# Eight buffers for x, the gate columns packed, gates and first projections interleaved per piece of x, and a new order of work

### What is the reference?

```python
def _gated_deltanet(x, w_in, conv_w, a_log, dt_bias, norm_g, w_out):
    qkv, z, beta_logit, a_logit = jnp.split(x @ w_in, [...], axis=-1)
    qkv = _causal_conv_silu(qkv, conv_w)
    q, k, v = jnp.split(qkv, ...)              # 8 heads of 128, chunks of 64
    beta = sigmoid(beta_logit)
    g = -jnp.exp(a_log) * softplus(a_logit + dt_bias)
    gc = jnp.cumsum(g, axis=-1)                # within a chunk
    # per chunk: a triangular solve, then a scan over chunks that carries a 128x128 state
    ...
    o = _rmsnorm(o, norm_g) * silu(z)
    return o @ w_out

for i in range(2):                             # i = 0: DeltaNet, i = 1: window attention
    y = mixer(i)(x, ...)
    x = _layernorm(DEEPNORM_ALPHA * x + y, ln_g[i], ln_b[i])
```

### What does the change do?

The pieces of x go to eight buffers instead of four, so all eight loads are issued at once. The 16 gate columns come as a packed array of their own. On TensorE each piece of x is followed by its 4 gate matmuls and 6 matmuls of group 0 (first half) or group 1 (second half). High and low parts of weight slice 0 are made before those of x, of slice 1 after the sixth piece. The turned gates and the two steps of decays move to groups 2 and 3; the high and low weight columns of the gates are summed by the turning matmul (`sel`) in place of two VectorE additions. The order of tiles, the values of `PRIORITY` (now up to four values for a queue, by its progress) and `START` are new, and the planner takes group 1 as free.

```diff
 TILE_ORDER = [(tile[0], int(tile[1])) for tile in (
-    "k0 k1 v0 q0 v1 q1 k2 v2 k3 q2 v3 k4 "
-    "k5 v4 k6 q3 v5 q4 k7 q5 v6 v7 q6 q7").split()]
+    "k0 k1 v0 q0 k2 v1 q1 v2 k3 v3 q2 k4 "
+    "v4 k5 k6 q3 q4 q5 v5 q6 k7 v6 v7 q7").split()]
...
-START, LATENCY = 31.0, (0.15, 0.22)
+START, LATENCY = 27.0, (0.15, 0.22)
...
 PRIORITY = {
-    "pe": ("scan1 0.001, scan0 -0.011, ...
+    "pe": ("scan1 -0.001/-0.016/-0.007/-0.01, scan0 -0.088/0.001/-0.014/-0.023, ...
...
-            add("pe", "mm", ("mm", g, q), 0.0 if g == 0 else 0.235 * STEP * part,
+            add("pe", "mm", ("mm", g, q), 0.0 if g < 2 else 0.235 * STEP * part,
...
-        x_raw = [flat8(k_dec[0]), flat8(k_dec[1]), flat8(v_tok[0]), flat8(v_tok[1])]
+        x_raw = [*(flat8(k_dec[i]) for i in range(KEY_RING)), flat8(v_tok[0]), flat8(v_tok[1]), kT[2][:, :], kT[3][:, :]]
...
             for n in range(NK):
                 b, j = n // 4, n % 4
-                if n >= 4:
-                    sp.wait_ge(S["s_xlo"], n - 3)
-                sp.dma_start(x_raw[n % 4].rearrange("p (k n) -> p k n", k=2),
-                             xt[:, 2 * j:2 * j + 2, HALF * b:HALF * (b + 1)]).then_inc(s_x[n % 4], 16)
+                sp.dma_start(x_raw[n].rearrange("p (k n) -> p k n", k=2),
+                             xt[:, 2 * j:2 * j + 2, HALF * b:HALF * (b + 1)]).then_inc(s_x[n], 16)
...
             pe.wait_ge(S["s_wglo"], 1)
-            input_gates(0)
-            for q in range(0, GROUP, STEP):
-                project(0, q)
-            input_gates(1)
-            for q in range(0, GROUP, STEP):
-                if q == 6:
...
-                project(1, q)
...
+            for n in range(NK):
+                b, j = n // 4, n % 4
+                pe.wait_ge(S["s_xlo"], n + 1)
+                for i in range(4):
+                    mm = pe.matmul(ps[0:32, 2 + b, :], wg[:, 2 * j + i // 2, :],
+                                   (act_hi, act_lo)[i % 2][b][:, 2 * j + i // 2, :], start=(j == 0 and i == 0), stop=(j == 3 and i == 3))
+                if j == 3:
+                    mm.then_inc(S["s_gates"], 1)
+                for q in range(2 * PASSES * j, 2 * PASSES * (j + 1), STEP):
+                    project(b, q)
+
+            def turned_gates():
+                pe.wait_ge(S["s_const"], 22)
+                pe.wait_ge(S["s_gev"], 2)
+                for c in range(NT):
+                    mm = pe.matmul(ps[:, 4, 2 * GH * c:2 * GH * (c + 1)], gates[:, c * P:(c + 1) * P], sel[0:32, :], start=True, stop=True)
+                mm.then_inc(S["s_gtr"], 1)
...
-            act.dma_start(wg_raw[:, :, :], wa_rows[:, :, GATE_COL:GATE_COL + 2 * GH]).then_inc(S["s_wg"], 16)
+            act.dma_start(wg_raw[:, :, :], w_gates).then_inc(S["s_wg"], 16)
             fetch_slice(act, 0)
...
+            fetch_slice(act, 1)
             act.wait_ge(S["s_wg"], 16)
             act.activation(wg[:, :, 0:2 * GH], wg_raw[:, :, :], ACT.Copy).then_inc(S["s_wghi"], 1)
-            for n in range(NK):
...
-                if n == 1:
-                    fetch_slice(act, 1)
-                if n == 3:
-                    high_slice(act, 0)
+            high_slice(act, 0)
...
+            for n in range(NK):
+                high_x(n)
+                if n == 3:
+                    fetch_slice(act, 2)
+                elif n == 5:
+                    high_slice(act, 1)
             gates_out(0)
...
             dve.tensor_tensor(wg[:, :, 2 * GH:4 * GH], wg_raw[:, :, :], wg[:, :, 0:2 * GH].bitcast(F32), ALU.subtract)\
                .then_inc(S["s_wglo"], 1)
+            low_slice(dve, 0)
             for n in range(NK):
```

More of the change, by code:

```diff
@@ L142 @@
 FIRST = 3
-START, LATENCY = 31.0, (0.15, 0.22)
+START, LATENCY = 27.0, (0.15, 0.22)
 LANDING = {"fetch": 4.5, "decays": 4.8, "gather": 3.9, "load": 3.0, "scatter": 2.3, "inverse": 3.2, "place": 2.8, "L": 0.35, "B": 0.35}
 PRIORITY = {
[9 rows of a table removed]
-    "pool": ("inv 4.494, norm 2.27, mask 4.575, factor 4.127, low 2.272"),
-    "sp": ("out 6, into -1.339, rows -2.844, late -1.003"),
[14 rows of a table added]
+    "pool": ("inv 4.969/3.496/4.251/3.769, norm 4.448, mask 3.767, factor 3.835, low 4.253"),
+    "sp": ("out 8/6.005/8/8, into 5.796/4.715/7.998/8, rows 6.56, late 7.74/7.67/7.731/7.67"),
 }
@@ L298, in steps_of_layers @@
                 for t in range(WT):
-                    add("act", "gate", ("zt", a, t), 0.6, ("pe", "Z", a, 15), a and ("dve", "zt", 0, t) or
+                    add("act", "gate", ("zt", a, t), 0.6, ("pe", "Z", a, 15), t and ("pe", "VT", GH - 1, 1), a and ("dve", "zt", 0, t) or
                         ("dve", "piece", NG - 1, CONV_K - 1))
@@ L394, in plan @@
     queues = steps_of_layers()
-    hold = {(eng, entry.split()[0]): float(entry.split()[1]) for eng, entries in PRIORITY.items() for entry in entries.split(", ")}
+    holds = {(eng, entry.split()[0]): [float(part) for part in entry.split()[1].split("/")]
+             for eng, entries in PRIORITY.items() for entry in entries.split(", ")}
     known = {step for queue in queues.values() for step, _, _ in queue}
@@ L404, in plan @@
             step, cost, after = queues[key][at[key]]
+            hold = holds[key][len(holds[key]) * at[key] // len(queues[key])]
             if any(d not in ends for d in after):
@@ L407, in plan @@
             ready = max([free.get(key[0], START)] + [ends[d] + LATENCY[key[0] == "pe"] + (LANDING.get(d[1], 0) if d[0] != "dve" and (d[0], d[1][0]) not in (("act", "L"), ("act", "B")) else 0) for d in after])
-            if best is None or (round(ready + hold[key], 3), rank) < best[0]:
-                best = (round(ready + hold[key], 3), rank), key, step, cost, ready
+            if best is None or (round(ready + hold, 3), rank) < best[0]:
+                best = (round(ready + hold, 3), rank), key, step, cost, ready
         if best is None:
@@ L434, in wait, with hybrid_trunk @@
         self.eng.wait_ge(self.sem, self.n)
-def hybrid_trunk(nc, xt, x_tok_in, w_tiles, wa, a_w_out, gate_bias, conv_in, a_norm_g, wb, b_w_out, b_sinks,
+def hybrid_trunk(nc, xt, x_tok_in, w_tiles, w_gates, wa, a_w_out, gate_bias, conv_in, a_norm_g, wb, b_w_out, b_sinks,
                  ln_g, ln_b, rope_cos, rope_sin, mask_in, out):
@@ L541, in hybrid_trunk @@
         rank1 = main_buf(st, "rank1", [P, 48])
+        sel = main_buf(st, "sel", [P, 2 * GH])
         powers = main_buf(st, "powers", [P, 2])
@@ L623, in hybrid_trunk @@
         S = {n: sem(n) for n in names}
-        s_x = [sem(f"s_x{i}") for i in range(4)]
+        s_x = [sem(f"s_x{i}") for i in range(NK)]
         s_wraw = [sem(f"s_wraw{i}") for i in range(LATE_RAW)]
@@ L763, in _ @@
                 b, j = n // 4, n % 4
-                if n >= 4:
-                    sp.wait_ge(S["s_xlo"], n - 3)
-                sp.dma_start(x_raw[n % 4].rearrange("p (k n) -> p k n", k=2),
-                             xt[:, 2 * j:2 * j + 2, HALF * b:HALF * (b + 1)]).then_inc(s_x[n % 4], 16)
-                if n == 3:
-                    sp.dma_start(convw[:, :, :], conv_in).then_inc(S["s_small"], 16)
-                    sp.dma_start(bias2[:, :, :], gate_bias.partition_broadcast(P)).then_inc(S["s_small"], 16)
-                    sp.dma_start(norm_g[:, :], a_norm_g.partition_broadcast(P)).then_inc(S["s_small"], 16)
+                sp.dma_start(x_raw[n].rearrange("p (k n) -> p k n", k=2),
+                             xt[:, 2 * j:2 * j + 2, HALF * b:HALF * (b + 1)]).then_inc(s_x[n], 16)
             sp.wait_ge(S["s_const"], 15)
@@ L893, in _ @@
             steps.next(pool.memset(xT[2][:, :, :], 0.0))
+            steps.next(pool.tensor_tensor(sel[0:32, :], ident[0:32, 0:2 * GH], ident[0:32, 2 * GH:4 * GH], ALU.add))
             inner = Link(pool, S["s_pool"])
@@ L956, in _ @@
         def _(pe):
[L957 to L964, removed]
             def project(g, q):
@@ L1010, in _ @@
-            g_all = sc["g"][:, :, :].rearrange("p h c -> p (h c)")
-            for q in range(0, GROUP, STEP):
[L1012 to L1022, removed]
+            for n in range(NK):
[8 more added lines that the diff above has]
+                    project(b, q)
@@ new lines, in turned_gates, with summed_decays @@
+            def turned_gates():
[4 more added lines that the diff above has]
+                mm.then_inc(S["s_gtr"], 1)
+            def summed_decays():
+                g_all = sc["g"][:, :, :].rearrange("p h c -> p (h c)")
+                pe.wait_ge(S["s_gd"], 3)
+                pe.matmul(ps[:, 4, 256:320], tri, g_all, start=True, stop=True)
+                pe.matmul(ps[:, 4, 320:384], tri[:, P - 1:P].broadcast_to([P, P]), g_all,
+                          start=True, stop=True).then_inc(S["s_gc"], 1)
@@ L1023, in _, with turned_decays @@
+            def turned_decays():
+                pe.wait_ge(S["s_gd"], 5)
+                pe.transpose(ps[0:64, 4, 384:512], sc["gc"][:, :, :].rearrange("p h c -> p (h c)"), ident[:, :])\
+                  .then_inc(S["s_gc"], 1)
```

(56 more changed lines are left out.)

### What does the profiler show before the change?

One profiled execution on the slowest core, in us unless ns is written; L12 is line 12 of the kernel. 1 busy time (PEld: TensorE's weight loads), 2 busy tenths in 40 slices (PEclk: granted clock), 3 DMA queues, 4 the chain that ended last, 5 costly groups with the idle time before them and its releaser, 6 DMA issues.

```text
span 487.0 us, 11157 instructions; the slowest of 8 cores (480.6 to 487.0 us)
## 1 busy us (share of the span) xinstructions
PE 449.3 (92%) x4225; PEld 370.9 (76%) x4225; DVE 370.5 (76%) x775; ACT 260.1 (53%) x711; POOL 180.4 (37%) x331
## 2 busy tenths in 40 slices
PE   1999999999999999999999999999797988788993
PEld 0578888778878788888888888898585866677882
DVE  2667799786887787878878887788586565879796
ACT  2665676454546455645663664455443253466762
POOL 5001158281532531540460730800000036987860
PEclk9999999999999999999999999999898799999998
DMA  7722244423442333115224433127446649545551
GB/s 215 252 71 96 90 145 135 119 59 80 93 110 64 101 68 97 40 40 151 68 64 122 90 109 77 49 53 225 139 133 215 125 112 219 181 137 173 171 175 44
DMA packets 57126, 57.33 MB, mean 118 GB/s; under 512 B 38064, under 2 KB 40688, under 8 KB 57072
## 3 DMA queue, kind: packets, MB, share of 16 engines
q1 hardware_dynamic: 48240, 31.90, 26.1%
q10 hardware_dynamic: 8832, 24.71, 15.8%
HBM read 52.76 MB, written 2.79 MB: 114 GB/s over the span
## 4 chain that ended last, share of the span: by engine, by line
PE 80%; DVE 9%; DMA 5%; ACT 3%; issue 2%; SPq 0%; DVEq 0%; ACTq 0%
PE ps L978 39%; PE ps L992 5%; PE ps L1141 3%; PE ps L1155 3%; PE ps L1050 3%; PE ps L1127 3%; PE ps L1181 3%; DMA w_raw<-in_wb 3%; DMA v_tok<-in_xt 2%; PE ps L1308 2%; PE ps L1226 2%; PE ps L1034 2%; PE ps L962 2%; PE ps L1288 1%; PE ps L1042 1%
## 5 line engine op out<-in xcount | busy, mean ns | idle before, releaser
L978 PE MATMUL ps<-act_hi,w_lo 128*128 128x512 f32 (+1 forms) x320 | 123.4, 386 | 0.0
L978 PE MATMUL ps<-act_lo,w_hi 128*128 128x512 f32 (+1 forms) x320 | 123.3, 385 | 0.0
L978 PE MATMUL ps<-act_hi,w_hi 128*128 128x512 f32 (+1 forms) x320 | 123.1, 385 | 0.0
L1613 DVE SCALAR_TENSOR_TENSOR conv<-xs,convw,conv 128x512 f32<-128x512 f32 (+1 forms) x120 | 84.6, 705 | 20.3 <-ACT xs L1407 18.0
L690 ACT ACTIVATE w_hi<-w_raw 128x512 fp32r<-128x512 f32 x132 | 75.6, 623 | 15.8 <-DMA w_raw<-in_wb 7.2
L978 PEld LDWEIGHTS ps<-act_lo,w_hi 128*128 128x128 f32 x320 | 60.5, 189 | 7.5
L978 PEld LDWEIGHTS ps<-act_hi,w_hi 128*128 128x128 f32 x320 | 60.6, 189 | 7.4 <-issue 0.3
L978 PEld LDWEIGHTS ps<-act_hi,w_lo 128*128 128x128 f32 x320 | 60.4, 189 | 7.6
L699 POOL TENSOR_TENSOR w_lo<-w_raw,w_hi 128x512 fp32r<-128x512 f32 x44 | 59.6, 1390 | 14.9 <-ACT w_hi L690 14.9
L922 POOL TENSOR_TENSOR rank<-inverse,blocks 128x24 f32<-128x24 f32 (+10 forms) x120 | 43.8, 365 | 54.4 <-DMA inverse<-blank 43.3
L699 DVE TENSOR_TENSOR w_lo<-w_raw,w_hi 128x512 fp32r<-128x512 f32 x88 | 59.5, 702 | 2.5 <-ACT w_hi L690 2.3
(11 more groups left out here) (252 smaller groups left out, 952.6 us busy)
## 6 DMA issues: line engine op xcount, KB each, us to landing
w_raw<-in_w_tiles ACTq DMA_DIRECT2D x24, 512.0 KB, 3.6
w_raw<-in_wb SPq DMA_DIRECT2D x18, 512.0 KB, 4.8
blocks<-blocks_in SPq DMA_DIRECT2D x32, 128.0 KB, 2.9
w_raw<-in_wa ACTq DMA_DIRECT2D x8, 512.0 KB, 4.7
w_raw<-in_a_w_out ACTq DMA_DIRECT2D x8, 512.0 KB, 4.3
w_raw<-in_b_w_out SPq DMA_DIRECT2D x8, 512.0 KB, 4.3
decay<-gc_rows ACTq DMA_DIRECT2D x7, 512.0 KB, 3.9
k_dec<-in_xt SPq DMA_DIRECT2D x4, 512.0 KB, 7.7
```

What stands on the lines that cost most here:

```text
L978: mm = pe.matmul(ps[:, g % 2, 0:WIDTH[g]], lhs[:, k * P:(k + 1) * P], rhs[:, k, cols], start=(i == 0), stop=(i == GROUP - 1))
L1613: ins = dve.scalar_tensor_tensor(conv[b][:, :], xs[b][:, first:first + wide], convw[:, k, tile:tile + 1], conv[b][:, :], ALU.mult, ALU.add)
```

### How long did it take before?

| | before |
|---|---|
| time, median of 3 | 488.6 us (487.77 to 489.64) |
| profiled execution, its own time | 488.77 us |
| its span, slowest core (fastest core) | 487.0 us (480.6 us) |
| PE busy | 449.3 us, 92% |
| DVE busy | 370.5 us, 76% |
| ACT busy | 260.1 us, 53% |
| POOL busy | 180.4 us, 37% |
| HBM traffic | 114 GB/s over the span |

### What happened to the run time?

The kernel needs nearly the same time, 0.39% more.

The change made the kernel slower: 491.05 us in place of 488.6 us, the ratio is 1.0039 with a 95% interval of 1.002 to 1.0057. Times in this document are medians of all executions of a kernel, the ratios leave out those in which some cores ran at a lower granted clock (nine of 14 for the early gates with the old turning), and where the two disagree the ratio counts. The profiled execution took 491.35 us, against 488.77 us.

The account below looks back on a forecast made before the run. The prediction took TensorE to bound the kernel almost everywhere. From 488.6 us it took off 3.6 us for the opening and 0.8 us for the order, giving 484.2 us, range 480.5 to 487.3 us.

Parts of the forecast that it names:

- 3.6 us in the opening: Start of the kernel: groups 0 and 1 end at 30 to 31 us against 34.06 us, 3 to 4 us saved.
- The first matmul, taken at 9.5 to 10.5 us: TensorE's start: first matmul at 9.5 to 10.5 us, where TensorE had waited 10.1 us for its first operand.
- this obstacle: Before the first matmul: high and low parts of weight slice 0 come ahead of x, offsetting the earlier landing.
- 80 matmuls at 0.231 us and 2 us for slow ones: Work through groups 0 and 1: 32 gate and 48 projection matmuls, 18.5 us, plus about 2 us for nine slow ones.
- The turning costs what it did: Turning of the gates, moved behind group 1: its cost was taken as unchanged.
- What the opening saves should reach the end: TensorE is busy 239.2 of 240 us from 60 to 300 us, so the 3.6 us should last unless the order returns it.
- The order, taken at 0.8 us: After 365 us, where TensorE idles 22.4 of 122 us: finer priorities and a true opening may win 1 us; 0.8 taken.
- The way to the other side: New tile order delays the last heads or a weight slice; the end waits 5 us longer, giving 489.5 us.

Follow-up runs that it names:

- early gates with the old turning: Kernel after the change, with gates and decays earlier on TensorE and the gates turned by eight transposes and two VectorE additions: ratio 0.9963 (0.9920 to 1.0005).

### Why was the prediction wrong?

The prediction was 484.2 us, faster by 3.6 us in the opening and 0.8 us in the order. The measured time is 491.05 us, ratio 1.0039, outside the range.

- **The main cause: the new opening costs time, under either order of work.** With the old order kept and only the opening changed the kernel took 491.96 us (ratio 1.0048, 1.0023 to 1.0074). With the old opening kept and only the order changed it took 487.24 us (0.9960, 0.9939 to 0.9980). Together they give 491.05 us. So the opening cost 2.3 us (489.05 times 0.0048) under the old order and 3.8 us (491.05 less 487.24) under the new one. Of its parts one was put back alone, the turning of the gates (eight transposes and two VectorE additions in place of eight products with `sel`), and nearly all of the time came back: 487.86 us, ratio 0.9973 (0.9945 to 1.0001). The traces account for 1.4 to 1.5 us of these 3.2 us.
- **The first matmul, taken at 9.5 to 10.5 us: missed.** The eight cores start it at 12.8 us on average, and at 12.2 us before. On the slowest core weight slice 0, issued at 1.29 us, landed at 9.24 us; its high part took 1.15 us on ScalarE, and only then came those of x (0.96 us) and the low part (1.24 us). The prediction named this obstacle and gave it no time. With the parts of slice 0 made behind the first piece of x the first matmul came at 8.9 us and the last projections of q, k and v at 325.3 us in place of 328.0 us. The landing took 7.95 us, with the loads of x running beside it; the two 512 KB weight loads issued at 338 and 340 us of the same kernel took 5.1 us. The Trainium skill says (DMA: Bandwidth & Descriptors, "Queues, rings and completion order") that each DMA engine goes round-robin between the queue rows that have work, one row for each of the two issuing engines. The slow landing of a slice that stands first but for the gate columns in its own queue agrees with that.
- **80 matmuls at 0.231 us and 2 us for slow ones: right.** From 12.76 to about 32.9 us are 20.1 us, and the sum was 20.5 us. TensorE did not wait once between. Groups 0 and 1 ended 1.2 us earlier than before by the profiled cores, where 3 to 4 us were forecast.
- **"The turning costs what it did": missed.** Eight transposes took 0.61 us; eight fp32 products with `sel` are 16 matmul records and 1.88 us. With the transposes and the two VectorE additions back, the last projections started 1.4 us earlier. The Trainium skill says (TensorE: Matmul & The Clock Gate, "Terms") that on trn2 matmuls have a transpose mode that is four times faster for FP32. Here the transposes took a third of the products' time with twice their columns (32 against 16), so the trace agrees in direction.
- **What the prediction did not look at: who waits for the gates.** Gates and projections piece by piece put 18 projection matmuls ahead of the last gates, which now come at 31.8 us in place of 28.3 us, and the turning comes behind both groups. The kernel gives VectorE and ScalarE their steps in a fixed order. VectorE stands until the gates are turned (L1007), works through their steps in turn with ScalarE, and only then convolves the second half of head 0's keys (L1628). Its timeline after:

```profile
35.73 0.23 DVE L1655 TENSOR_TENSOR o_all<-ps,bias 128x64 f32<-128x64 f32 x1 [4.95 <-PE ps L1007]
...
39.41 2.23 DVE L1628 SCALAR_TENSOR_TENSOR conv<-xs,convw,conv 128x512 f32<-128x512 f32 x3
```

  In the kernel before the same two rows start at 30.20 and 35.39 us. ScalarE stands behind this convolution (L1422), and then behind the decays (L1447, L1435 before); its next four weight parts (L698) and the squares of head 0's keys (L1455, L1443 before) come after both. Its timeline before, and then after:

```profile
38.29 0.24 ACT L1435 ACTIVATE sc_exp<-gates_sum 128x64 f32<-128x64 f32 x1
...
41.34 0.26 ACT L1443 ACTIVATE ps<-ps 128x128 f32<-128x128 f32 x1 [1.47 <-DVE k_dec L1680]
```

```profile
41.67 0.63 ACT L1422 ACTIVATE th<-conv 128x512 f32<-128x512 f32 x1 [1.96 <-DVE conv L1628]
42.91 0.26 ACT L1447 ACTIVATE sc_exp<-gates_sum 128x64 f32<-128x64 f32 x1 [0.60 <-DVE o_all L1678]
...
43.36 2.18 ACT L698 ACTIVATE w_hi<-w_raw 128x512 fp32r<-128x512 f32 x4
...
46.49 0.27 ACT L1455 ACTIVATE ps<-ps 128x128 f32<-128x128 f32 x1
```

  The squares start at 46.49 us instead of 41.34 us, and TensorE waits for them with the products of these keys:

```profile
47.78 1.16 PE L1052 MATMUL ps<-kT 128*128 128x128 f32 x8 [1.29 <-ACT ps L1455]
```

  That wait is 1.26 to 1.29 us on all eight cores of the changed kernel and 2.06 us or more on all eight with the old order. None of the sixteen cores with the old opening has it; the kernel before waits at most 0.46 us for the second half of these products. It goes with the place of the gates in TensorE's order and not with how early they come. From VectorE's first step on the turned gates to these products there are 12.0 us on every core of the changed kernel (35.73 to 47.78 us here), and the same 12.0 us and the same wait with the old turning and with slice 0 made later, where all comes 2.6 us earlier. Moving gates and decays ahead on TensorE put a wait of 1.3 us at 40 us in its place; the last projections came 0.7 us earlier, and so had the first matmul.
- **The sum by these rows.** Against the kernel with the old opening and the same order: groups 0 and 1 end 1.3 us earlier (28.4 us for the last gate matmul, plus itself, 24 projections and the turning, is 34.7 us; 31.8 us plus itself and 6 projections is 33.4 us), the turning that follows costs 1.9 us, the wait 1.3 us. That is 1.9 us later in all, and the last projections start just as much later (328.0 against 326.1 us).
- **"What the opening saves should reach the end": it held up to the last projections, and then more was lost.** The kernels with the old and the new opening, both in the new order, are 1.9 us apart at the last projections of q, k and v and 5.3 us apart at the first matmul of keys and values (408.6 against 413.9 us), and stay so. The 3.4 us between come on top and do not follow from the lateness: with the parts of slice 0 made behind x the last projections start 0.8 us earlier than with the old opening (325.3 against 326.1 us), and keys and values still 2.9 us later (411.5 us). They arise within the projections of z, the gating input of layer 0: the first of these starts 1.1 us later than with the old opening and the last, at 369.8 us, 5.0 us later. The cause stays open. The 128 KB load of the last head's solve meets the weight loads of z here, and from before to after its landing goes from 2.4 to 5.3 us (KB each, median us to landing):

```profile
xc<-blocks_out SPq DMA_DIRECT2D x1, 128.0 KB, 2.4
```

```profile
xc<-blocks_out SPq DMA_DIRECT2D x1, 128.0 KB, 5.3
```

  but the old opening in the new order, the fastest of these kernels, has

```profile
xc<-blocks_out SPq DMA_DIRECT2D x1, 128.0 KB, 10.4
```

  so slow landings come with the order and do not tell the openings apart. Two things do differ. Seven of eight cores of the changed kernel wait 1.2 to 2.5 us in front of a projection of z at 344 to 348 us, and none with the old opening; but none with the old turning either, where the stretch is as long. And the mean granted clock from 345 to 372 us is 0.87 against 0.92. Neither was isolated.
- **The order, taken at 0.8 us: right in direction, under-sized.** It gained about 2 us with the old opening. Its room was not only behind 365 us, as the prediction had it: the last projections of q, k and v start 1.8 us earlier than before (326.1 against 327.9 us). The way to the other side that the prediction named as strongest, a new order that delays the end, was the wrong one to fear.

### What carries over to other kernels?

Interleaving work so that an engine is never idle moves results apart as well as together: before gates and projections are mixed, ask who waits for the last gate, and follow it through the in-order engines. A wait that goes away may have moved: look for a new one of its length ahead of it. Take the start of a bound engine from the chain of everything that its first operand passes, an in-order queue's earlier items included. Price a replaced operation by its own rows and not by the one that it replaces: eight products took three times as long as eight transposes. When a change has two halves, run each half alone before explaining either from the combined trace.

### What did the runs show that I had not expected?

The chain from the turned gates over VectorE and ScalarE to the first key products is the same 12.0 us on every core of the change, of the old turning and of the later slice 0, wherever it starts. The kernels with the new opening in the new order need 83.8 to 86.2 us from the last projections of q, k and v to the first matmul of keys and values, whether these projections come early or late, and the one with the old opening 82.5 us. Eight loads of x at once did not bring all pieces earlier: by means over the cores ScalarE begins the second, third, fifth, sixth and seventh piece 0.7 to 1.2 us earlier than with four buffers, but the fourth at 16.9 us instead of 15.4 us and the last at 24.7 us instead of 24.1 us. The load of weight slice 1 is issued at about 4 us there, and behind 10 us before, so this is not the buffers alone. Putting only layer 1 back to its old order cost 3.4 us more, though every step was one that the faster kernel before had run in that sequence.
